# Matmuls that nobody reads, placed in the forward scan of a Mamba-2/Fourier backbone block

## The diff under test

A helper issues n matmuls of 128x128 by 512 columns from data at rest into a PSUM bank. It is called with 9 and 5 before the two context states of the forward direction, with 8 after them, and with 8 and 6 inside the first latent chunk, all into the score bank of odd chunks, which nothing has to read at that time; and once ahead of the first mask matmul of every exponent group (4 a chunk, 64 in all), into the exponent bank which that mask matmul then overwrites. Nothing reads the results, and no other instruction or wait is changed.

```diff
+        def pe_dense(pe, bank, n):
+
+            for _ in range(n):
+                pe.matmul(PB(bank), lhsT=xbcBC[:, 0, 0:128], rhs=xbcBC[:, 0, 0:512], start=True, stop=True)
+
         def pe_bwd(pe):
...
             for cc in (0, 1):
+                pe_dense(pe, SC[1], 9 if cc == 0 else 5)
                 pe.wait_ge(*(hst.at(2, 1, 1) if cc == 0 else hst.at(0, 0, 1)))
                 pe_state(pe, cc, 0, cc % 2, ST0)
+            pe_dense(pe, SC[1], 8)
 
         def pe_expo(pe, cc, g):
 
@@ -932,6 +939,8 @@
                 if cc > 2 or g > 0:
                     pc, pg = (cc, g - 1) if g > 0 else (cc - 1, 3)
                     pe.wait_ge(*eex.at(pc, pg, d))
+                if d == 0:
+                    pe_dense(pe, EX[0], 1)
                 o = PB(EX[d])[:, 0:384].rearrange("p (j q) -> p j q", j=3)
...
             for cc in range(2, NCH + 2):
                 if cc < NCH:
                     pe_expo(pe, cc, 0)
+                    if cc == 2:
+                        pe_dense(pe, SC[1], 8)
                     pe_off(pe, cc, 0)
                 if 2 < cc <= NCH:
                     pe_y(pe, cc - 1, 2)
                 if cc < NCH:
                     pe_expo(pe, cc, 1)
+                    if cc == 2:
+                        pe_dense(pe, SC[1], 6)
                     pe_off(pe, cc, 1)
```

## What the kernel has to compute

```python
D_MODEL, BATCH, SEQ, CTX_LEN, CHUNK = 1024, 8, 2048, 256, 128
SSD_HEADS, SSD_HEAD_DIM, SSD_GROUPS, HEADS_PER_GROUP, D_STATE = 12, 64, 4, 3, 128

def ssd_scan(xdt, dA, Bm, Cm, h0, with_output):
    ...
    a_cs = jnp.cumsum(aq, axis=2)
    a_end = a_cs[:, :, -1]
    st = jnp.einsum('bcsgn,bcsgr,bcsgrp->bcgrpn', Bq, jnp.exp(a_end[:, :, None] - a_cs), xq)

    def step(h, inp):
        s_c, a_c = inp
        return jnp.exp(a_c)[..., None, None] * h + s_c, h

    h_fin, h_in = lax.scan(step, h0, (jnp.moveaxis(st, 1, 0), jnp.moveaxis(a_end, 1, 0)))
    ...
    seg = a_cs[:, :, :, None] - a_cs[:, :, None]
    lower = jnp.tril(jnp.ones((CHUNK, CHUNK), dtype=bool))[:, :, None, None]
    decay = jnp.exp(jnp.where(lower, seg, -jnp.inf))
    scores = jnp.einsum('bcqgn,bcsgn->bcqsg', Cq, Bq)
    y_diag = jnp.einsum('bcqsg,bcqsgr,bcsgrp->bcqgrp', scores, decay, xq)
    y_off = jnp.einsum('bcqgn,bcgrpn,bcqgr->bcqgrp', Cq, h_in, jnp.exp(a_cs))
    return (y_diag + y_off).reshape(b, L, SSD_HEADS, SSD_HEAD_DIM), h_fin

def reference(...):
    ...
    y_c, hf_c, hb_c = ssd_bidir(xs_c, B_c, C_c, dt_c, dt_bias[l], a_log[l], h0, h0, keep_ctx)
    ...
    y_x, _, _ = ssd_bidir(xs_x, B_x, C_x, dt_x, dt_bias[l], a_log[l], hf_c, hb_c, True)
    x = x + gm_x * rms_norm(mixer_output(uf_x, z_x, xs_x, y_x, d_skip[l], g_ssd[l], w_out[l]), g_post_mix[l])
    hx2 = modulate(rms_norm(x, g_pre_ffn[l]), sf_x, cf_x)
    x = x + gf_x * rms_norm(swiglu(hx2, w_gate[l], w_up[l], w_down[l]), g_post_ffn[l])
    return x
```

## Baseline

| | |
|---|---|
| Time, 3 runs | 1244.05 us median (1239.24 to 1247.23) |
| Span of the profiled execution | 1235.8 us (the slowest core; cores 1225.8 to 1235.8) |
| TensorE, VectorE, ScalarE, GpSimd busy | 86%, 41%, 34%, 23% |
| Period of one forward chunk (off product of one chunk at 509.62 us, of the next at 521.88 us) | 12.26 us |
| Exponential (L1268, 2 a group) | 492 ns |
| State copy to bf16 (L1300), square (L1284), transposes out (L1278), on ScalarE | 840, 835, 801 ns |
| Weights (L1602), one half of a state product out (L1616), y sums (L1626, L1627), on VectorE | 954, 549, 681 and 415 ns |

### One profiled run, no edit

How to read it: one execution, slowest core, us unless ns; L and a number is a source line. 1 busy time by engine, 2 the same in 40 slices (tenths; PEclk the granted TensorE clock), 3 DMA queues, 4 the chain that set the end, 5 groups by cost and what they waited for, 6 DMA issues and landing times.

```text
span 1235.8 us, 18113 instructions; the slowest of 8 cores (1225.8 to 1235.8 us)
## 1 busy us (share of the span) xinstructions
PE 1065.8 (86%) x5853; PEld 532.5 (43%) x5853; DVE 502.9 (41%) x858; ACT 415.6 (34%) x811; POOL 281.1 (23%) x346
## 2 busy tenths in 40 slices
PE   1389999979995569999987766999999999999997
PEld 1244555534454335454543333444444444444443
DVE  3342325565544866565655653222211044222034
ACT  3252224423443535555554574111111021111021
POOL 5020000001101655555541000111202231122101
PEclk9999999989996555555558897999999999999999
DMA  9949265166610000000306323556645489679412
GB/s 211 159 111 138 19 147 56 13 93 86 88 48 18 9 1 2 1 1 2 69 1 137 94 77 52 68 69 79 78 64 76 55 138 177 85 103 133 56 35 119
DMA packets 101584, 91.70 MB, mean 74 GB/s; under 512 B 20632, under 2 KB 90904, under 8 KB 101368
## 3 DMA queue, kind: packets, MB, share of 16 engines
q0 software_dynamic: 90240, 55.63, 35.2%
q1 hardware_dynamic: 11256, 34.93, 8.9%
HBM read 137.39 MB, written 8.78 MB: 118 GB/s over the span
## 4 chain that ended last, share of the span: by engine, by line
PE 71%; DMA 9%; DVE 6%; ACT 6%; issue 5%; POOL 2%; DVEq 0%; ACTq 0%; POOLq 0%; SPq 0%
PE ps L1065 12%; PE ps L1072 12%; PE ps L1097 9%; PE ps L762 7%; DMA arena<-w_in 5%; DMA arena<-w_ada 4%; PE ps L788 4%; PE ps L748 3%; PE ps L937 3%; PE ps L1113 3%; PE ps L936 3%; PE ps L1031 3%; PE ps L962 2%; DVE arena L1580 1%; DVE arena L1587 1%
## 5 line engine op out<-in xcount | busy, mean ns | idle before, releaser
L1065 PE MATMUL ps<-arena 128*128 128x512 bf16 x704 | 168.0, 382 | 4.3 <-SPq L656 3.3
L1072 PE MATMUL ps<-arena 128*128 128x512 bf16 x704 | 166.6, 379 | 0.0
L762 PE MATMUL ps<-arena 128*128 128x512 bf16 (+3 forms) x664 | 143.0, 365 | 15.0 <-DMA arena<-w_in 12.0
L1721 DVE TENSOR_TENSOR arena<-arena,ps 128x512 bf16<-128x512 bf16 x88 | 60.5, 688 | 233.3 <-PE ps L1072 233.3
L1366 ACT ACTIVATE arena<-ps 128x512 bf16<-128x512 f32 x88 | 52.5, 597 | 243.8 <-PE ps L1065 243.8
L1097 PE MATMUL ps<-arena 128*128 128x512 bf16 x528 | 117.8, 383 | 4.1 <-DVE arena L1732 3.1
L1065 PEld LDWEIGHTS ps<-arena 128*128 128x128 bf16 x704 | 69.0, 98 | 88.6 <-issue 6.7
L1072 PEld LDWEIGHTS ps<-arena 128*128 128x128 bf16 x704 | 69.0, 98 | 83.6 <-issue 0.8
L762 PEld LDWEIGHTS ps<-arena 128*128 128x128 bf16 (+1 forms) x664 | 64.5, 99 | 82.6 <-issue 20.8
L1268 ACT ACTIVATE arena<-ps 128x384 bf16<-128x384 f32 x128 | 61.2, 492 | 88.9 <-PE ps L937 88.7
L1602 DVE TENSOR_TENSOR arena<-arena,ps 128x768 bf16<-128x768 bf16 x64 | 61.1, 954 | 73.8 <-ACT arena L1268 73.4
(11 more groups left out here) (184 smaller groups left out, 1478.3 us busy)
## 6 DMA issues: line engine op xcount, KB each, us to landing
arena<-x SPq DMA_DIRECT2D x32, 512.0 KB, 4.8
arena<-w_ada POOLq DMA_DIRECT2D x12, 1024.0 KB, 12.4
arena<-w_gate POOLq DMA_DIRECT2D x22, 512.0 KB, 6.9
arena<-w_up POOLq DMA_DIRECT2D x22, 512.0 KB, 8.9
arena<-w_down POOLq DMA_DIRECT2D x44, 256.0 KB, 5.1
out<-arena SPq DMA_DIRECT2D x16, 512.0 KB, 2.8
arena<-w_in POOLq DMA_DIRECT2D x16, 256.0 KB, 9.7
arena<-dftc SPq DMA_DIRECT2D x8, 256.0 KB, 5.5
```

What stands on the lines that cost most here:

```text
L762: ins = pe.matmul(PB(pa)[0:wc, 0:ntok], lhsT=w[:, k, 0:wc], rhs=rhs, start=(k == 0), stop=(k == 7))
L1065: ins = pe.matmul(PB(gb), lhsT=wgs[n % 2][:, k, fi * 128:(fi + 1) * 128], rhs=h2T[:, k, tok0:tok0 + 512], start=(k == 0), stop=(k == 7))
L1072: ins = pe.matmul(PB(ub), lhsT=wus[n % 2][:, k, fi * 128:(fi + 1) * 128], rhs=h2T[:, k, tok0:tok0 + 512], start=(k == 0), stop=(k == 7))
L1721: dve.tensor_tensor(out=hT[:, fc, tg * 512:(tg + 1) * 512], in0=sg[tg], in1=PB(1 if tg == 0 else 3), op=ALU.mult).then_inc(*hid.inc(hh, fc ...
```

## A guess before measuring

TensorE at half clock was taken to bound the forward scan; 16 chunks gaining 1.86 us each make 30 us, less 4 us at the start, so 1244 - 26 = 1218 us, 8 times in 10 between 1207 and 1250 us.

## Timing with the edit

The edit cost 1.1% of the run time.

The changed kernel takes 1256.89 us (median of 4 runs, 1253.42 to 1259.07) against 1245.36 us for the kernel before in the runs beside it: a ratio of 1.011, 95% interval 1.0076 to 1.0144. It is slower by 11.5 us, where 26 us less had been forecast. In some executions of any of these kernels the cores of one die show a lower granted clock and take some per cent longer; the medians given for the experiments count them, the ratios and the profiles do not.

What follows compares the result with a forecast made beforehand.

Steps and rivals of the forecast that it cites:

- What bounds the forward scan: Forward scan: TensorE bounds it at half clock (0.50, 1.2 GHz), busy 9.58 of 10 us, a chunk taking 12.26 us.
- That the opening raises the clock: Start of the forward scan: the 36 opening matmuls make the clock rise before the first chunk is over.
- That it costs some 4 us: Opening matmuls: the first nine fit into 3.91 us of idle time, the others delay the first chunk by some 4 us.
- That one wide matmul a group keeps the clock up: Forward chunks: with one wide matmul a group the raised clock stays up, as no TensorE gap lasts several microseconds.
- The period at full clock: Forward chunk at full clock: 3.2, 4.0, 1.1, 1.64 and 0.5 us through the other engines make 10.4 us.
- that TensorE no longer bounds the chunk at full clock: Forward chunk: TensorE's work halves to about 6 us, with 0.9 us of added matmuls, leaving other engines to bound it.
- The way to the other side: Forward scan: clock stays at or falls to 0.50, 64 matmuls of 0.43 us cost up to 27 us; slower, chance 0.18.

## Looking back

### Why the prediction was wrong

The prediction was 1218 us, faster by 26 us; measured were 1256.89 us, slower by 11.5 us. Its reading of what bounds the scan was right, its step that the clock would stay up failed, and with that step the sign.

**Main cause.** The clock rose and did not stay. It was at 1.00 (2.4 GHz) for three steps from chunk to chunk, 10.1, 9.8 and 10.5 us, and then back at 0.50 (1.2 GHz) for most of the remaining twelve. There the four added matmuls of a chunk are a cost, since TensorE is what bounds the chunk: 13.5 us a step where it was 12.2 to 12.4. (The clock is the granted one; a step is the time from one chunk's copy of the carried state on ScalarE to the next.) On one core (core 0) the first three steps gave 3.6 us and the last twelve took 13.0 us; with 1.0 us behind the last chunk this makes 10.4 of the 11.5 us. Three kernels show it from different sides. With the 36 opening matmuls alone, and none in the groups, the kernel took 1238.38 us, as before (1238.07). With the 64 group matmuls alone it took 1260.53 us. With two of them a group instead of one, the clock held on all cores and it took 1218.80 us, a ratio of 0.9845.

**What bounds the forward scan** was said to be TensorE at half clock. Right: an exponential on ScalarE takes 491 ns at half clock and 489 ns at full clock, yet a chunk changes with the clock alone. In the kernel with 8 matmuls of 256 columns ahead of each product with the incoming state and none in the groups, one core ran its chunks at 2.4 GHz in 10.1 us each while another ran the same ones at 1.2 GHz in 13.5 us. The Trainium skill says in "TensorE: Matmul & The Clock Gate", "What's actually happening", that "the default state is throttled, and activity releases the throttle"; the rise from 0.51 to 1.00 inside the first burst agrees.

**That the opening raises the clock** was right. **That it costs some 4 us** was wrong: it costs nothing. From the last backward state copy to the first forward one, where 22 of the 36 lie, it is 8.0 us with and without them, and the first step, where the other 14 lie, is 9.5 us with the opening alone against 9.9 before. The 4 us stood without a sum. The first burst, in a wait of 3.91 us, raises the clock, and the next two run at twice the speed, in good part in waits for VectorE and GpSimd.

**That one wide matmul a group keeps the clock up** is the step that failed. It rested on two arguments: a stretch of 3 us elsewhere at 1.00 with TensorE busy 1.98 of them, and the absence of any TensorE gap of several microseconds in a chunk. The second premise is true and not enough: the largest gap in the changed kernel's forward chunks before the fall was 1.46 us and the clock fell all the same. With the 8 matmuls of 256 columns in place of the group matmuls it fell on two cores with no gap above 0.55 us in their chunks, while two matmuls a group held it across gaps of up to 1.32 us. The first argument was a snapshot inside a stage whose 512-column matmuls came before and after, and says nothing of what a sustained pattern gets. The kernel before had a warning in it that I did not weigh: its forward scan kept TensorE busy 9.58 of 10 us for some 190 us and never left 0.50, so a TensorE that is nearly always busy was no sign that the clock would be at 1.00.

**The period at full clock** was worked out as 10.4 us from the chain through the other engines. Measured: 9.8 and 10.5 us in the changed kernel, 9.4 us with no group matmuls, 10.6 us with one a group and 8 of 256 columns ahead of the product with the incoming state, 11.0 us with two a group. So the size was near, but in part by luck: **that TensorE no longer bounds the chunk at full clock** holds only in part. The same second step takes 9.4, 9.8 and 10.3 us with none, one and two matmuls a group, so four added matmuls of 512 columns lengthen even a full-clock chunk by 0.4 to 0.5 us. With 8 of 256 columns added as well, TensorE's instructions make at least 38% of the chain that ends last (520 to 542 us), though with two a group two of GpSimd's instructions make 42% of it and no TensorE line more than 4%. The sum also counted 16 chunks at 12.26 us, where the first of the 15 steps took 9.9 us before, at half clock. Where the clock held throughout, the gain was 19 and 24 us (1218.80 and 1213.73 us against 1238.07), with twice the added columns a chunk; the 26 us forecast for this kernel were reached by none.

**The way to the other side** was named, the clock falling back to 0.50, at up to 27 us and a chance of 0.18 (1244 and 27 make 1271 us, where the prediction has 1268). Its full price was not paid, as three or four chunks ran fast, and a half-clock chunk grew by 13.5 - 12.2 = 1.3 us, not 4 x 0.43 = 1.7 us, for TensorE had been idle some 0.4 us in each. With the group matmuls alone, where on the slowest core almost every chunk ran at half clock, the cost was 22 us. The mechanism was worth far more than 0.18, and its time lay outside the stated range.

What stays open is which property of the pattern the clock follows. With the same 2048 added columns a chunk put ahead of the product with the incoming state, where TensorE had been idle, the fall came after two, three or six steps on different cores of one run, and one core kept 2.4 GHz for seven steps while another ran the same chunks at 1.2 GHz. With 4096 added columns a chunk the clock was kept, or lost and regained, in all three kernels that had them; the rule behind it was not found.

### What to carry to other kernels

Matmuls that nobody reads are a bet on the clock: won, they gave back 10 to 13% of a stage that TensorE bounds (its 15 steps took 164.4 and 157.8 us where they had taken 181.7); lost, four of them cost 1.3 us of each half-clock chunk. So look at the granted clock to the end of the stage and on every core, not where it rises, and if it falls, try more before removing them: here one a group lost 1.1% and two a group won 1.5%. Put them where TensorE waits anyway; raising the clock in such a wait was free, and with half of the 4096 added columns in a wait a chunk took 10.6 us, with all of them in the groups 11.0. With all 4096 in that one wait the clock was lost in between on seven of eight cores, and the kernel took 1219.88 us.

### What the runs showed of the hardware that was not expected

- The clock fell in the changed kernel with no TensorE gap beyond 1.46 us in the forward chunks, and on two cores of the kernel with 8 matmuls of 256 columns and none in the groups with none beyond 0.55 us; with two a group it held across gaps of 1.32 us. In the kernel before it stayed at 1.2 GHz for 190 us with TensorE busy 96% of the time in matmuls of 64 to 384 columns.
- It is not a property of the program alone. With the group matmuls but no opening, it rose in the first chunk on five cores and not on three; the forward part differed by 9 us (191.3 and 200.4 us) between cores of one run (the forward part is the sum of the 15 steps from one chunk's state copy to the next). In the kernel with 8 matmuls of 256 columns ahead of the product with the incoming state and none in the groups it differed by 29 us (162.8 and 191.6 us).
- Once down, it came back for some microseconds in the next chunks on six of the eight cores of the changed kernel. On core 7 of the changed kernel it read 0.61 at 484 to 486 us, 1.00 for the 6 us after, and 0.60 at 492 to 494 us:

```profile
484.00:486.00 2.00, 2.00 (x17) 1.13 (x15) 1.78 (x3) 0.05 (x1) 2.00 (x2) 0.61 0.00 0
486.00:488.00 2.00, 2.00 (x22) 1.03 (x21) 0.74 (x2) 1.79 (x5) 1.10 (x1) 1.00 0.00 0
...
492.00:494.00 2.00, 1.59 (x15) 1.21 (x15) 1.72 (x4) 0.38 (x1) 0.00 (x0) 0.60 0.00 0
```
